# Expert products of a decoder layer: 32-row units with a roaming first quarter, three products a step instead of two

## The chip, the core and the metric

The kernel runs on one core of one Trainium2 chip. Its time is the device time of one execution in microseconds (us). TensorE has an array of 128 by 128 cells; a product takes a stationary tile (its weights, loaded first) and streams a moving tile through it, and may use a part of the array's columns only. TensorE writes to PSUM; VectorE (DVE), ScalarE (ACT) and GpSimd (POOL) do the elementwise work; SyncE (SP) issues most DMAs.

## What is computed

One decoder layer on 1024 tokens of width 1024 in float32: a combined projection, three mixers (RWKV-7, RG-LRU, stick-breaking attention), an output projection, a LayerNorm, and a mixture of 16 experts with two experts a token, then a second LayerNorm. The change concerns the experts:

```python
scores = softmax(x2d @ router_w + router_b)
grouped = scores.reshape(n_tok, 4, 4)
sel = argmax(sum(top_k(grouped, 2)[0], -1), -1)        # one group of four experts
top_vals, top_idx = top_k(cand, 2)                     # two experts of that group
expert_ids = sel * 4 + top_idx
gates = top_vals / sum(top_vals)
...
xb = x2d[tok]
h = silu(xb @ w_gate[e]) * (xb @ w_up[e])              # 1024 -> 512
yb = (h @ w_down[e]) * g[:, None]                      # 512 -> 1024
acc = acc.at[tok].add(yb)
x = layer_norm(ALPHA * x + acc)
```

There are 2048 rows (1024 tokens, two experts each) for 16 experts. How many go to each depends on the data.

## The kernel before

Every engine has its own program, written out by hand in the order in which it runs; semaphores join them. All but the expert stage is straight code. The change is in the plan of the expert stage, its loops and its buffers.

*The plan.* After the router, DVE counts the rows of each expert (`count`, line 1766 on) and lays them out in blocks of 128 rows, one block a round. Before, a block has two halves of `C` = 64 rows for two different experts. The first eight experts are one side, the last eight the other; DVE ranks each side by how many halves its experts need (`halves`, `key`, `rank`, lines 1768 to 1778) and pairs them. A pair takes as many rounds as the larger of its two. `tab` holds the rounds at which pairs begin and which experts they are; `place` is the position of every row. From `place` DVE builds one-hot matrices (lines 1809 to 1813), TensorE turns them into token lists per round (line 1854), and POOL gathers the rows of a round from `x1d` by an indirect DMA into `Xg` and adds its results into `sums` by another (`moe_pool`).

*The rounds.* `moe_pe` loops over the pairs, and in each pair over its rounds, with table reads at each loop's head (line 1910). A round (`body`) has a gate phase and an up phase of 8 steps each, 12 transposes of 128x128 (the next round's rows, lines 2009, and the hidden values, lines 2047 and 2052), and a down phase of 8 steps (2 halves by 4). A step is `two_experts` (line 2016): two products, one for each half of the block, into PSUM partitions 0 to 63 and 64 to 127, with the weights of one expert or the other as the moving operand. fp32 products appear in the trace as two records each, here called passes. ACT and DVE take gate, up and down out of PSUM and turn hidden values and rows for the next products.

*The weights.* An expert has three thirds of 2 MB (gate, up, down). `THIRDS` names five places for a third of both experts of a pair; the SP queue loads them (`load_third`, `moe_sp`), choosing experts by the table, and waits for the products that last used a place. XS, SQ, RK (RW and KB), TT and YT are the large buffers in SBUF that hold them. Three thirds of expert 0 are asked for before the routing.

Of the kernel before, what the change touches and what calls it, by code (L numbers as in the profile page):

```python
# [27 lines left out]
C = 64  # L28
NPAIR = RW_W // P
# [13 lines left out]
NPE = E_N // 2  # L43
MAXR = 2 * S // C + NPE


def wait(e, sem, v):

    if v > 0:
        e.wait_ge(sem, v)  # L50


def layer_kernel(nc, t, out):
    ctx = ExitStack()
    with ctx:
# [24 lines left out]

        RK = sb("RK", [P, RW_T + 6, S])
        RW = RK[:, 0:RW_T, :]
        KB = RK[:, RW_T:RW_T + 6, :]
        YT = sb("YT", [P, KT, S])
        SQ = sb("SQ", [P, 9, S])
        XS = sb("XS", [P, 12, S])
        TT = sb("TT", [P, 3, S])
# [29 lines left out]
        s_w = [sem(f"w_in_loaded{i}") for i in range(4)]  # L117
# [18 lines left out]
        s_xr = [sem(f"x_rows_loaded{i}") for i in range(6)]  # L136
# [10 lines left out]
        s_third = [sem(f"weight_thirds_loaded{k}") for k in range(5)]  # L147
# [1163 lines left out]
        LN2 = [XS[:, 0, :], XS[:, 1, :]]  # L1311
# [16 lines left out]
        tab = small(64).bitcast(I32)  # L1328
        NCOL = MAXR + 1
# [8 lines left out]
        rev4, rev16 = small(G_E), small(E_N)  # L1338
        earlier, rank_of = small(G_E * G_E), small(2 * G_E)
        rank, rank_at, e_iota, half_row = [small(E_N) for _ in range(4)]  # L1340
# [68 lines left out]
        def mixed_sp(e):  # L1409
# [15 lines left out]
            for n in range(3):  # L1425
                load_third(e, n, 0, 0)
# [228 lines left out]
        halves, key, in_order, zero, row_at, row_of = [small(E_N) for _ in range(6)]  # L1655
        rounds, r_end, r_sta = [small(NPE) for _ in range(3)]
        ahead_of, holds, weighed = [YT[:, 1, P * k:P * (k + 1)] for k in range(3)]
        pos_i, pos_h = [YT[:, 1, P * k:P * (k + 1)].bitcast(I32) for k in (3, 4)]
        n_int = small(E_N).bitcast(I32)
        place, place_f, empty = small(2 * NT), small(NCOL), small(NCOL)  # L1660
        place_i, place_b, place_r = [small(2 * NT).bitcast(I32) for _ in range(3)]

# [3 lines left out]
        gate_hot = YT[:, 2, 0:3 * NT * NCOL].bitcast(BF16).rearrange("p (k v c) -> p k v c", v=3, c=NCOL)  # L1666
        gate_bf = YT[:, 2, 3 * NT * NCOL:3 * NT * NCOL + 3 * NT].bitcast(BF16).rearrange("p (v k) -> p v k", v=3)
# [5 lines left out]
        def router_pool(e):  # L1673
# [4 lines left out]
            e.memset(key[:, 0:1], 0.0)  # L1678
# [3 lines left out]
            e.iota(rev16, [[-1, E_N]], base=E_N, channel_multiplier=0, allow_small_or_imprecise_dtypes=True)  # L1682
            e.iota(e_iota, [[1, E_N]], base=0, channel_multiplier=0, allow_small_or_imprecise_dtypes=True)
            e.iota(half_row, [[C, 2], [0, NPE]], base=0, channel_multiplier=0, allow_small_or_imprecise_dtypes=True)

            for n in range(NPE):
                r = NPE - 1 if n == 0 else (n - 1) // 2 if n % 2 else NPE - 1 - n // 2
                e.memset(rank_at[:, n:n + 1], float(r))
                e.memset(rank_at[:, NPE + n:NPE + n + 1], float(r + 1 if n else 0))
# [12 lines left out]
        def router_dve(e):  # L1702
# [51 lines left out]
            for k, oh in enumerate((oh1, oh2)):  # L1754
# [11 lines left out]
            step(e.tensor_scalar_add(n_int, count, float(C - 1)))  # L1766
            step(e.tensor_single_scalar(n_int, n_int, 6, ALU.logical_shift_right))
            step(e.tensor_scalar_max(halves, n_int, 1.0))

            step(e.scalar_tensor_tensor(key[:, 1:], halves[:, 1:], float(E_N), rev16[:, 1:], ALU.mult, ALU.add))  # L1770
            sides = lambda x: x.rearrange("p (s a b) -> p s a b", s=2, b=NPE)
            along = lambda x: x.rearrange("p (s o b) -> p s o b", s=2, o=1).broadcast_to([P, 2, NPE, NPE])
            across = lambda x: x.rearrange("p (s a o) -> p s a o", s=2, o=1).broadcast_to([P, 2, NPE, NPE])
            step(TTo(sides(ahead_of), along(key), across(key), ALU.is_gt))
            step(RED(rank.rearrange("p (s a) -> p s a", s=2), sides(ahead_of), AX.X, ALU.add))
            step(TTo(sides(holds), along(rank), across(rank_at), ALU.is_equal))
            step(TTo(sides(weighed), sides(holds), along(halves), ALU.mult))
            step(RED(in_order.rearrange("p (s a) -> p s a", s=2), sides(weighed), AX.X, ALU.add))
            step(TTo(rounds, in_order[:, 0:NPE], in_order[:, NPE:E_N], ALU.max))
            step(e.tensor_tensor_scan(r_end, rounds, zero[:, 0:NPE], 0.0, ALU.add, ALU.add))  # L1780
            step(TTo(r_sta, r_end, rounds, ALU.subtract))
            step(e.scalar_tensor_tensor(row_at.rearrange("p (s a) -> p s a", s=2), under(r_sta, 2), float(P),
                                        half_row.rearrange("p (s a) -> p s a", s=2), ALU.mult, ALU.add))
            step(TTo(sides(weighed), holds.rearrange("p (s a b) -> p s b a", s=2, b=NPE), along(row_at), ALU.mult))
            step(RED(row_of.rearrange("p (s a) -> p s a", s=2), sides(weighed), AX.X, ALU.add))

            e.wait_ge(s_qp, 2)
            step(e.tensor_copy(pos_i, PS[3][:, 0:NT * E_N]))
            step(e.tensor_single_scalar(pos_h, pos_i, 6, ALU.logical_shift_right))
            step(e.scalar_tensor_tensor(pos, pos_h, float(C), pos_i, ALU.mult, ALU.add))  # L1790
            step(TTo(te(lg), te(pos), under(row_of, NT), ALU.add))
# [4 lines left out]
            step(RED(place, te(k2), AX.X, ALU.add))  # L1796
            step(e.tensor_copy(place_i, place))
            step(e.tensor_single_scalar(place_b, place_i, 7, ALU.logical_shift_right))
            step(e.tensor_single_scalar(place_r, place_i, P - 1, ALU.bitwise_and))

            step(e.tensor_copy(tab[:, 0:NPE], r_sta))
            go(e.tensor_copy(tab[:, NPE:NPE + 1], r_end[:, NPE - 1:NPE]))
            go(e.tensor_scalar_add(tab[:, NPE + 1:NPE + 2], r_end[:, NPE - 1:NPE], -2.0))
            step(TTo(sides(weighed), sides(holds), along(e_iota), ALU.mult))
            step(RED(in_order.rearrange("p (s a) -> p s a", s=2), sides(weighed), AX.X, ALU.add))
            e.tensor_copy(tab[:, E_N:2 * E_N], in_order).then_inc(s_tab, 1)
# [8 lines left out]

# [26 lines left out]
        def router_pe(e):  # L1842
# [16 lines left out]
            for n in range(2 * NT):  # L1859
# [12 lines left out]
        THIRDS = [[[flat(XS[:, 0:4, :])], [flat(SQ[:, 0:4, :])]],  # L1872
                  [[flat(XS[:, 4:8, :])], [flat(SQ[:, 4:8, :])]],
                  [[flat(XS[:, 8:12, :])], [flat(KB[:, 0:4, :])]],
                  [[flat(RW[:, 0:4, :])], [flat(RW[:, 4:8, :])]],
                  [[flat(KB[:, 4:6, :]), flat(TT[:, 0:2, :])], [flat(YT[:, 5:8, :]), SQ[:, 8, :]]]]
        FIN = [XS[:, 2, :], XS[:, 3, :], *[SQ[:, i, :] for i in range(4)], KB[:, 4, :], KB[:, 5, :],
               YT[:, 6, :], YT[:, 7, :]]
        LAST_Y, last_sums = YT[:, 5, :], PS[0]
        last_diag = YT[:, 3, HB:HB + P]  # L1880
        toks_across, same = PS[2][:, HB - P:HB], SQ[:, 8, 0:P]
        Xg, XgT, Yb = YT[:, 0, :], YT[:, 1, :], YT[:, 4, :]
        Sg, Hh, HhT = YT[:, 2, 0:HB], YT[:, 2, HB:2 * HB], YT[:, 3, 0:HB]

        def load_third(e, n, k, x):

            j = n % 3
            w, width = t[("w_gate", "w_upx", "w_down")[j]], (E_F, E_F, D)[j]
            src = (w[x] if isinstance(x, int) else w[bass.ds(x, 1)].rearrange("o a b -> (o a) b"))
            src = src.rearrange("(a p) f -> p a f", p=P)  # L1890
            at = 0
            for piece in THIRDS[n % 5][k]:
                rows = piece.shape[1] // width
                e.dma_start(piece.rearrange("p (a f) -> p a f", f=width), src[:, at:at + rows, :])\
                 .then_inc(s_third[n % 5], 16)
                at += rows

        def third_loaded(n):

            return 16 * (n // 5 + 1) * sum(len(x) for x in THIRDS[n % 5])  # L1900

        def third_cols(n, k, a, size):

            for piece in THIRDS[n % 5][k]:
                if a < piece.shape[1]:
                    return piece[:, a:a + size]
                a -= piece.shape[1]
# [4 lines left out]
        def but_two(e):  # L1912
            return table(e, NPE + 1, MAXR - 2, NPE - 2)

        def ahead(e, *sems):


            for x in sems:
                e.sem_inc(x)

        def moe_sp(e):
            for i in range(4, NT):
                store_x1(e, i)
            wait(e, s_tab, 1)

            for n in range(3 * NPE):
                pair = n // 3
                if n == 3:
                    wait(e, s_acc, 16 * NT)
                    wait(e, s_ys, 16)  # L1930
                if n >= 5:
                    before_it = n - 5
                    r = table(e, before_it // 3 + 1, MAXR, 1)
                    if before_it % 3 == 2:
# [493 lines left out]
```

## Time and profile before

| | us |
|---|---|
| median of 3 runs | 1286.82 |
| lowest and highest run | 1283.96, 1287.33 |
| span of the profiled execution | 1280.2 |
| TensorE busy in it | 1215.6 |
| VectorE, ScalarE, GpSimd busy | 522.0, 377.4, 170.4 |

The span goes from the first to the last instruction of one profiled execution; the page gives no other time of that execution. Times in the rows are us from the span's start, durations us or, where marked, ns. The granted clock is that of TensorE, 1.00 being 2.4 GHz. PEld is the weight load of TensorE, which lies beside its products. The expert rounds run from about 791 to 1265.

### The profile page before, as it was taken

What the parts mean: (1) busy time and instruction counts of PE and PEld (TensorE: products, weight loads), DVE (VectorE), ACT (ScalarE), POOL (GpSimd) and SP (SyncE); (2) the same over time, 40 slices, a digit from 0 to 9 for tenths busy, and PEclk for the clock granted to TensorE, in tenths of its full rate; (3) what the DMA queues carried; (4) which work ended last, traced back from release to release, by engine and by line L of the source; (5) the groups of instructions that cost most, each with busy time, mean ns of one, the idle gap of its engine ahead of it and who ended that gap; (6) DMA issues with size and microseconds to landing.
All of it is one profiled execution on the core that took longest, in us unless ns stands there. A gap on an engine that the chain in (4) does not pass through costs nothing.

```text
span 1280.2 us, 23357 instructions
## 1 busy us (share of the span) xinstructions
PE 1215.6 (95%) x9687; PEld 590.0 (46%) x9688; DVE 522.0 (41%) x893; ACT 377.4 (29%) x575; POOL 170.4 (13%) x232
## 2 busy tenths in 40 slices
PE   8999999999989999998999974999999999999995
PEld 3444444444567777775445542333333333333332
DVE  7266531445178777874354346110101111011147
ACT  0054313334155555555322120111111111111134
POOL 4133200000022211210000000011010101101011
PEclk9999999999999999999999987999999999999998
DMA  5100011100000101001706105977599398759556
GB/s 214 66 33 33 34 49 50 34 27 6 1 3 3 36 4 36 3 4 68 280 1 249 66 33 219 340 245 247 194 306 385 80 366 317 253 191 304 194 168 225
DMA packets 61446, 171.76 MB, mean 134 GB/s; under 512 B 3232, under 2 KB 3360, under 8 KB 61360
## 3 DMA queue, kind: packets, MB, share of 16 engines
q1 hardware_dynamic: 54384, 145.31, 30.2%
q0 software_dynamic: 6976, 25.20, 7.9%
q8 instruction: 66, 1.08, 0.3%
q14 instruction: 20, 0.16, 0.0%
HBM read 145.34 MB, written 25.17 MB: 133 GB/s over the span
## 4 chain that ended last, share of the span: by engine, by line
PE 88%; DVE 5%; ACT 3%; DMA 2%; issue 2%; POOLq 0%; SPq 0%; DVEq 0%; POOL 0%; ACTq 0%
PE PS L2016 33%; PE PS L242 10%; PE PS L1460 8%; PE PS L354 8%; PE PS L363 3%; PE PS L815 3%; PE PS L340 2%; PE PS L1150 2%; PE PS L834 2%; PE PS L1159 2%; PE PS L1169 2%; PE PS L2009 2%; PE PS L1603 1%; PE PS L499 1%; PE PS L890 1%
## 5 line engine op out<-in xcount | busy, mean ns | idle before, releaser
L2016 PE MATMUL PS<-XS,YT 128*64 128x512 f32 x656 | 286.4, 593 | 2.2 <-DMA SQ<-in_w_upx 1.3
L2016 PE MATMUL PS<-SQ,YT 128*64 128x512 f32 x488 | 214.9, 593 | 0.0
L2016 PE MATMUL PS<-RK,YT 128*64 128x512 f32 x672 | 211.1, 593 | 0.0
L2016 PEld LDWEIGHTS PS<-XS,YT 128*64 128x64 f32 x656 | 88.5, 137 | 182.9 <-issue 179.6
L2151 DVE TENSOR_TENSOR YT<-YT,PS 128x256 f32<-128x256 f32 x42 | 15.8, 417 | 260.2 <-PE PS L2016 260.2
L1460 PE MATMUL PS<-SQ,YT 128*128 128x512 f32 x256 | 114.0, 594 | 0.6 <-issue 0.6
L2016 PEld LDWEIGHTS PS<-RK,YT 128*64 128x64 f32 x672 | 65.9, 137 | 74.8 <-issue 74.8
L354 PE MATMUL PS<-XS 128*128 128x512 f32 x224 | 97.4, 593 | 0.0
L1460 PEld LDWEIGHTS PS<-SQ,YT 128*128 128x128 f32 x256 | 47.7, 190 | 56.7 <-issue 56.5
L1983 POOL DMA_INDIRECT sums<-YT,RK x20 | 32.3, 1614 | 294.0 <-DVE YT L2171 294.0
L354 PEld LDWEIGHTS PS<-XS 128*128 128x128 f32 x224 | 42.3, 190 | 54.4 <-issue 53.9
L2016 PEld LDWEIGHTS PS<-SQ,YT 128*64 128x64 f32 x488 | 65.9, 137 | 0.0
L2171 DVE TENSOR_SCALAR YT<-PS,RK 128x512 f32<-128x512 f32 x21 | 15.8, 750 | 122.2 <-PE PS L2016 122.2
L815 PE MATMUL PS<-XS 64*64 64x64 f32 x1920 | 47.8, 226 | 8.0 <-ACT XS L972 6.8
L2095 ACT COPY YT<-PS 128x256 f32<-128x256 f32 x21 | 7.8, 373 | 155.7 <-PE PS L2052 155.7
L2016 PE MATMUL PS<-YT 128*64 128x512 f32 x120 | 53.6, 593 | 0.0
L2104 ACT ACTIVATE YT<-PS,RK 128x512 f32<-128x512 f32 x21 | 14.5, 689 | 124.6 <-PE PS L2016 124.6
L815 PEld LDWEIGHTS PS<-XS 64*64 64x64 f32 x1920 | 36.8, 134 | 24.5 <-ACT XS L972 12.5
L766 POOL COPY XS<-ident 128x384 f32<-128x384 f32 x16 | 11.4, 736 | 247.7 <-PE PS L363 195.4
L1182 ACT COPY XS<-PS 128x512 f32<-128x512 f32 (+3 forms) x72 | 35.2, 489 | 30.1 <-PE PS L1159 29.7
L242 PE MATMUL PS<-XS 128*128 128x512 f32 x96 | 43.3, 593 | 0.0
L242 PE MATMUL PS<-SQ,YT 128*128 128x512 f32 x96 | 43.3, 593 | 0.0
(433 smaller groups left out, 1917.7 us busy)
## 6 DMA issues: line engine op xcount, KB each, us to landing
RK<-in_w_down SPq DMA_DIRECT2D x6, 2048.0 KB
XS<-in_w_in SPq DMA_DIRECT2D x21, 512.0 KB, 3.2
XS<-in_w_gate SPq DMA_DIRECT2D x5, 2048.0 KB
XS<-in_w_upx SPq DMA_DIRECT2D x5, 2048.0 KB
XS<-in_w_down SPq DMA_DIRECT2D x5, 2048.0 KB
RK<-in_w_gate SPq DMA_DIRECT2D x5, 2048.0 KB
SQ<-in_w_gate SPq DMA_DIRECT2D x4, 2048.0 KB
RK<-in_w_upx SPq DMA_DIRECT2D x4, 2048.0 KB
```

Source lines behind the costliest of these rows:

```text
L242: m = e.matmul(quarter(p, i), left[:, k * P:(k + 1) * P], right[:, k, :], start=k == 0, stop=k == 3)
L340: m = e.matmul(PS[n][:, half * HB:(half + 1) * HB], XS[:, 8 + n, kt * P:(kt + 1) * P], XS[:, kt, half * HB:(half + 1) * HB], start=kt == 0 ...
L354: m = e.matmul(acc[:, half * HB:(half + 1) * HB], XS[:, 8 + n % 4, kt * P:(kt + 1) * P], XS[:, kt, half * HB:(half + 1) * HB], start=kt == ...
L363: m = e.matmul(acc[:, 0:SBA_W], XS[:, kt, i * P:(i + 1) * P], wv[:, kt, :], start=kt == 0, stop=kt == KT - 1)
L815: ins = e.matmul(acc[to, 3 * n * C:(3 * n + 1) * C], left, right, start=True, stop=True)
L834: ins = e.matmul(block64(RB(2 * (lv % 2)), q, n), block64(M1, q, n), block64(U_, q, n), start=True, stop=True)
L1150: ins = e.matmul(Z[:, hh, 0:w], SQ[h, g, i * P:(i + 1) * P], SQ[h, 3 + g, lo:hi], start=True, stop=True)
L1159: ins = e.transpose(PS[1][:, k * P:(k + 1) * P], E2[u % 2][:, hh, k * P:(k + 1) * P], ident[:, :])
L1182: e.copy(AT2[u % 2][:, hh, 0:w], PS[1][:, 0:w]).then_inc(s_bt, 1)
L1460: ins = e.matmul(PS[i % 2][:, half * HB:(half + 1) * HB], YT[:, kt, i * P:(i + 1) * P], WO[kt][:, half * HB:(half + 1) * HB], start=kt == ...
L1983: e.indirect_dma_start(sums, bass.IndirectOffsetOnAxis(put_tok, 0), Yb, None, compute_op=ALU.add)\
L2016: ins = e.matmul(acc[r, :], rows[:, r], third_cols(n, k, at, HB), start=start, stop=stop)
```

## The change

Blocks are now laid out in units of `U` = 32 rows. The experts come in a fixed order (`TURN`: the first of each group, then the second of each). Every expert has at least one round of its own, up to four units a round; a unit left over is put into the first quarter (rows 0 to 31) of one of the next rounds, up to two experts later, or, when three units are together, into a round of its own. So the weights of the first quarter roam: they are those of the round's expert or of one of the two before it. Each step is `three_blocks`: a product for rows 0 to 31 with the roaming expert's weights, whose address TensorE computes in a register, one for rows 32 to 63 and one for rows 64 to 127, both with the round's expert.

There are 16 loops, one an expert. The weights are in ten slots of one third each (`HOLD`), addressed in one tensor `ALL` that spans the buffers; each third is one DMA with a fixed expert number. Five thirds are asked for before the routing and five more before the table is there. The plan on DVE is another one: scans in place of the ranking, and a longer computation of each row's position. Buffers of single rows and of the last normalization have moved. `tab` is written after the one-hots, and the largest number of rounds is 32 instead of 40.

```diff
+U = 32
-NPE = E_N // 2
-MAXR = 2 * S // C + NPE
+TURN = [g * G_E + j for j in range(G_E) for g in range(E_G)]
+MAXR = 32
+SLOTS = 10
...
-            step(e.scalar_tensor_tensor(key[:, 1:], halves[:, 1:], float(E_N), rev16[:, 1:], ALU.mult, ALU.add))
...
+            step(e.tensor_scalar_max(whole, quads, 1.0))
+            step(e.scalar_tensor_tensor(left, whole, -4.0, units, ALU.mult, ALU.add))
+            step(e.tensor_scalar_max(left, left, 0.0))
+            go(e.tensor_tensor_scan(whole_sum, whole, zero, 0.0, ALU.add, ALU.add))
+            step(e.tensor_tensor_scan(left_sum, left, zero, 0.0, ALU.add, ALU.add))
+
+            step(e.scalar_tensor_tensor(thirds_i, left_sum, 43.0, tail, ALU.mult, ALU.add))
+            step(e.tensor_single_scalar(extra, thirds_i, 7, ALU.logical_shift_right))
+            go(e.scalar_tensor_tensor(lag[:, 1:], extra, -3.0, left_sum, ALU.mult, ALU.add))
+            step(TTo(r_end[:, 1:], whole_sum, extra, ALU.add))
...
+        HOLD = [AT_XS, AT_XS + 4, AT_XS + 8, AT_SQ, AT_SQ + 4, AT_RW, AT_RW + 4, AT_KB, AT_KB + 4, AT_SQ + 8]
...
+        def load_third(e, n):
+
+            j, at = n % 3, HOLD[n % SLOTS] * S
             w, width = t[("w_gate", "w_upx", "w_down")[j]], (E_F, E_F, D)[j]
...
+            e.dma_start(ALL[:, at:at + 4 * S].rearrange("p (a f) -> p a f", f=width),
+                        w[TURN[n // 3]].rearrange("(a p) f -> p a f", p=P)).then_inc(s_third[n % SLOTS], 16)
...
         def moe_sp(e):
-            for i in range(4, NT):
+            for i in range(4, NT - 1):
                 store_x1(e, i)
+            wait(e, s_op, NT)
+            for n in (3, 4):
+                load_third(e, n)
+            store_x1(e, NT - 1)
+            wait(e, s_xg, 16)
+            wait(e, s_acc, 16 * NT)
+            wait(e, s_ys, 16)
+            for n in range(5, SLOTS):
+                load_third(e, n)
             wait(e, s_tab, 1)
...
+            for n in range(SLOTS, 3 * E_N):
+                released(n - SLOTS)
+                load_third(e, n)
...
-        def two_experts(e, acc, rows, n, at, start, stop):
-
-            for k, r in enumerate(DIAG):
-                ins = e.matmul(acc[r, :], rows[:, r], third_cols(n, k, at, HB), start=start, stop=stop)
...
+        def three_blocks(e, acc, rows, n, at, roam, start, stop):
+
+            here = HOLD[n % SLOTS] * S + at
+            for r in (slice(0, U), slice(U, 2 * U), slice(2 * U, P)):
+                right = ALL[:, here:here + HB] if r.start else ALL[:, bass.ds(roam + at, HB)]
+                ins = e.matmul(acc[r, :], rows[:, r], right, start=start, stop=stop)
             return ins
...
-            for pair in range(NPE):
-                if pair == NPE - 1:
...
+            before = [None, None]
+            for expert in range(E_N):
+                if expert == E_N - 1:
                     e.wait_ge(s_same, 4)
                     e.matmul(toks_across, ones, last_diag, start=True, stop=True).then_inc(s_samep, 1)
-                with e.Fori(table(e, pair, MAXR), table(e, pair + 1, MAXR, 1)) as i:
-                    body(i, pair)
+                own = table(e, T_USED + expert, MAXR + 2) if expert else None
+                with e.Fori(table(e, T_END + expert, MAXR), table(e, T_END + expert + 1, MAXR, 1)) as i:
+                    body(i, expert, [i < x for x in (own, before[0]) if x is not None])
+                before = [own, before[0]]
```

On TensorE, the head of the first pair's loop and the first step of its gate phase stand like this before. Names are the tensors written and read, the size is that of the output; TENSOR_LOAD and ISA are reads of `tab` and work on registers:

```order
L1910 TENSOR_LOAD RK [waits block_table_ready]
L1910 ISA x2
L1910 TENSOR_LOAD RK
L1910 ISA x2
L2071 UNCONDITIONAL_BRANCH
L2030 REGISTER_ALU [waits weight_thirds_loaded0]
L2016 MATMUL PS<-XS,YT 64x512 [waits hidden_done_2,xgT_dve,xgT_act]
L2016 MATMUL PS<-SQ,YT 64x512
```

Now, at the head of the second expert's loop:

```order
L1904 TENSOR_LOAD RK
L1904 ISA x2
L1904 TENSOR_LOAD RK
L1904 ISA x2
L1904 TENSOR_LOAD RK
L1904 ISA x2
L2083 UNCONDITIONAL_BRANCH
L2039 REGISTER_ALU [waits w_in_or_weight_thirds_loaded3]
L2024 ISA [waits hidden_done_2,xgT_dve,xgT_act]
L2024 MATMUL PS<-ALL,YT 32x512 x2
L2024 MATMUL PS<-ALL,YT 64x512
L2024 ISA
```

Each step had two products of 64 output rows, by expert from XS and from SQ; it now has a register instruction, two products of 32 output rows (x2) and one of 64.

On SP's queue, from the last rows of normalized tokens (`x1d`, `sums`) on, it was:

```order
L1404 DMA x1d<-RK 128x1024 [waits norm1_dve]
L1405 DMA sums<-RK 128x1024
L1910 TENSOR_LOAD RK [waits block_table_ready]
L1910 ISA x2
L1894 ISA
L1894 DMA SQ<-in_w_gate 128x8x512
L1910 TENSOR_LOAD RK [waits block_rows]
L1910 ISA x2
```

and it is now:

```order
L1895 DMA ALL<-in_w_gate 128x8x512 [waits mixed_in_psum]
L1895 DMA ALL<-in_w_upx 128x8x512
L1409 DMA x1d<-RK 128x1024 [waits norm1_dve]
L1410 DMA sums<-RK 128x1024
L1895 DMA ALL<-in_w_down 128x4x1024 [waits y_stored,sums_initialized,block_rows]
L1895 DMA ALL<-in_w_gate 128x8x512
L1895 DMA ALL<-in_w_upx 128x8x512
L1895 DMA ALL<-in_w_down 128x4x1024
L1895 DMA ALL<-in_w_gate 128x8x512
```

Two thirds (the second expert's gate and up) stand ahead of the last store of rows, and the thirds after them no longer wait for the table.

## Rows read from the trace of the kernel before

**Rows 1.** The page's busy times and its chain by line.

```profile
PE 1215.6 (95%) x9687; PEld 590.0 (46%) x9688; DVE 522.0 (41%) x893; ACT 377.4 (29%) x575; POOL 170.4 (13%) x232
...
PE PS L2016 33%; PE PS L242 10%; PE PS L1460 8%; PE PS L354 8%; PE PS L363 3%; PE PS L815 3%; PE PS L340 2%; PE PS L1150 2%; PE PS L834 2%; PE PS L1159 2%; PE PS L1169 2%; PE PS L2009 2%; PE PS L1603 1%; PE PS L499 1%; PE PS L890 1%
```

**Rows 2.** The page's groups: line, engine, out<-in, xcount, busy us, mean ns, idle.

```profile
L2016 PE MATMUL PS<-XS,YT 128*64 128x512 f32 x656 | 286.4, 593 | 2.2 <-DMA SQ<-in_w_upx 1.3
...
L2151 DVE TENSOR_TENSOR YT<-YT,PS 128x256 f32<-128x256 f32 x42 | 15.8, 417 | 260.2 <-PE PS L2016 260.2
```

**Rows 3.** Timeline of TensorE: start us, length, operation; stage start and down phases.

```profile
790.93 0.61 PE L2016 MATMUL PS<-XS,YT 128*64 128x512 f32 x1 [0.90 <-DVE YT L2136]
...
808.02 0.64 PE L2016 MATMUL PS<-XS,YT 128*64 128x512 f32 x1
...
942.90 1.94 PE L2016 MATMUL PS<-RK,YT 128*64 128x512 f32 x8
...
1258.18 7.09 PE L2016 MATMUL PS<-RK,YT 128*64 128x512 f32 x32
```

**Rows 4.** Waits of TensorE, 791 to 1265: total us, times, longest.

```profile
PE PS L2016 <- DMA SQ<-in_w_upx: 1.3, 1, 1.3
PE PS L2016 <- DVE YT L2136: 0.9, 1, 0.9
```

**Rows 5.** Stretches: us, TensorE busy, granted clock, DMA share, GB/s.

```profile
200.00:500.00 300.00, 289.16 (x3873) 1.00 0.05 16
...
791.00:811.00 20.00, 18.74 (x90) 1.00 1.00 385
812.00:1254.00 442.00, 442.00 (x2124) 1.00 0.74 251
```

**Rows 6.** Timeline of TensorE inside a round, gate, up, transposes.

```profile
926.05 0.59 PE L2016 MATMUL PS<-XS,YT 128*64 128x512 f32 x1
926.05 0.59 PE L2016 MATMUL PS<-SQ,YT 128*64 128x512 f32 x1
926.48 0.59 PE L2016 MATMUL PS<-XS,YT 128*64 128x512 f32 x1
...
940.64 0.59 PE L2016 MATMUL PS<-XS,YT 128*64 128x512 f32 x1
...
941.17 0.66 PE L2009 MATMUL PS<-ident,YT 128*128 128x128 f32 x4
```

**Rows 7.** Timeline of TensorE, projections, with a change to 64x64 tiles.

```profile
60.11 3.60 PE L242 MATMUL PS<-XS 128*128 128x512 f32 x8
63.54 3.60 PE L242 MATMUL PS<-SQ,YT 128*128 128x512 f32 x8
67.07 3.65 PE L514 MATMUL PS<-RK,lru_w 64*64 64x512 f32 x16
70.65 3.70 PE L242 MATMUL PS<-XS 128*128 128x512 f32 x8
74.19 1.02 PE L242 MATMUL PS<-SQ,XS 128*128 128x512 f32 x2
```

**Rows 8.** Weight loads of TensorE at the down phase's beginning.

```profile
942.89 0.20 PEld L2016 LDWEIGHTS PS<-RK,YT 128*64 128x64 f32 x4 [0.17 <-issue]
943.38 0.14 PEld L2016 LDWEIGHTS PS<-RK,YT 128*64 128x64 f32 x2 [0.28 <-issue]
943.81 0.14 PEld L2016 LDWEIGHTS PS<-RK,YT 128*64 128x64 f32 x2 [0.28 <-issue]
```

**Rows 9.** Timeline of VectorE, last residual and planning.

```profile
753.95 1.22 DVE L1358 SCALAR_TENSOR_TENSOR RK<-RK,PS 128x1024 f32<-128x1024 f32 x1 [7.49 <-PE PS L1460]
...
770.23 0.17 DVE L1766 TENSOR_SCALAR RK<-PS 128x16 int32<-128x16 f32 x1
770.43 0.17 DVE L1767 TENSOR_SCALAR RK<-RK 128x16 int32<-128x16 int32 x1
...
778.07 0.83 DVE L1809 TENSOR_TENSOR YT<-RK 128x656 bf16<-128x656 int32 x1
```

More of the change, by code:

```diff
@@ L1337, in layer_kernel @@
         last_rows = small(2).bitcast(U32)
-        rev4, rev16 = small(G_E), small(E_N)
+        rev4 = small(G_E)
         earlier, rank_of = small(G_E * G_E), small(2 * G_E)
-        rank, rank_at, e_iota, half_row = [small(E_N) for _ in range(4)]
         NORM_D, NORM_A = 6, 3
@@ L1654, in layer_kernel @@
         c8 = [small(NT) for _ in range(3)]
[L1655 to L1659, printed above, removed]
+        zero, tail, whole, left, left_sum, whole_sum, n_own, packed, of_expert = [small(E_N) for _ in range(9)]
+        n_int, units, quads, thirds_i, extra = [small(E_N).bitcast(I32) for _ in range(5)]
+        edges, lag = small(2 * E_N + 3), small(E_N + 1)
+        r_end, r_used = edges[:, 0:E_N + 1], edges[:, E_N + 1:2 * E_N + 2]
         place, place_f, empty = small(2 * NT), small(NCOL), small(NCOL)
         place_i, place_b, place_r = [small(2 * NT).bitcast(I32) for _ in range(3)]
+        at_pos, at_own, at_lag, at_first, at_96, at_row96, at_over, at_units = [
+            YT[:, 6, 2 * NT * k:2 * NT * (k + 1)].bitcast(I32) for k in range(8)]
+        at_past, at_fixed, at_roam, at_diff, at_base = [YT[:, 6, 2 * NT * k:2 * NT * (k + 1)] for k in range(8, 13)]
         row_hot = YT[:, 3, :].bitcast(BF16)
@@ L1779, in router_dve @@
[L1779 to L1784, printed above, removed]
@@ L1785, in router_dve @@
-            step(RED(row_of.rearrange("p (s a) -> p s a", s=2), sides(weighed), AX.X, ALU.add))
+            step(e.tensor_scalar_add(n_int.rearrange("p (j g) -> p j g", j=G_E), count.rearrange("p (g j) -> p j g", j=G_E),
+                                     float(U - 1)))
+            go(e.tensor_single_scalar(units, n_int, 5, ALU.logical_shift_right))
+            step(e.tensor_single_scalar(quads, n_int, 7, ALU.logical_shift_right))
+            step(e.tensor_scalar_max(whole, quads, 1.0))
@@ L1787, in router_dve @@
             e.wait_ge(s_qp, 2)
[L1788 to L1791, printed above, removed]
+            step(e.scalar_tensor_tensor(te(lg), te(PS[3][:, 0:NT * E_N]), 4096.0, under(of_expert, NT), ALU.mult, ALU.add))
             both = lambda x: x.rearrange("p (k m) -> p k m", k=2)
@@ L2011, in xg_transposes, with roaming @@
                 ins.then_inc(s_xgp, 1)
-        def two_experts(e, acc, rows, n, at, start, stop):
-            for k, r in enumerate(DIAG):
-                ins = e.matmul(acc[r, :], rows[:, r], third_cols(n, k, at, HB), start=start, stop=stop)
+        def roaming(e, n, behind):
+            if not behind:
+                return HOLD[n % SLOTS] * S
+            here, one, two = [HOLD[(n - back) % SLOTS] * S for back in (0, 3, 6)]
+            start = here + behind[0] * (one - here) + (behind[1] * (two - one) if len(behind) > 1 else 0)
+            places = (here, one, two)[:1 + len(behind)]
+            return nc.s_assert_within(start, min(places), max(places),
+                                      skip_runtime_bounds_check_because="a sum of steps from slot to slot")
+        def three_blocks(e, acc, rows, n, at, roam, start, stop):
[3 more added lines that the diff above has]
+                ins = e.matmul(acc[r, :], rows[:, r], right, start=start, stop=stop)
             return ins
@@ L2025, in moe_pe, with body @@
             e.wait_ge(s_tab, 1)
-            def body(i, pair):
-                n = 3 * pair
-                e.wait_ge(s_third[n % 5], third_loaded(n))
+            def body(i, expert, behind):
+                n = 3 * expert
+                roam = [roaming(e, n + j, behind) for j in range(3)]
+                e.wait_ge(s_third[n % SLOTS], third_loaded(n))
                 e.wait_ge(s_ta, i + 1)
```

164 lines of the change are left out of this document (71 added, 93 removed).

## The prediction

> **What bounds the kernel now.** I read the page's busy times and its chain first: TensorE is busy 95% of the span, and a third of the whole span is on line 2016 in the chain that ended last, the expert products, with no other line above 10% [rows 1]. That line's groups come next: every product takes a 128x64 stationary tile against 128x512 moving, in records of 0.59 us, and the DVE product of line 2151 runs 42 times, two per round, so the expert stage made 21 rounds [rows 2]; the other groups of line 2016 differ in the weights' buffer alone. The timeline of TensorE then gives the round. The down phase of the first round begins at 808.02, that of the seventh at 942.90, that of the last at 1258.18: 22.48 us a round up to the seventh, (1258.18 - 808.02) / 20 = 22.51 on the mean [rows 3]. Loop and table reads between pairs of experts lie in that interval and don't show. TensorE waits 2.2 us in the whole stage, 1.3 of them for a weight load and 0.9 for VectorE, both once [rows 4]. The stage has the full clock, and the DMA engines are 74% busy after its first 20 us [rows 5]. So the stage is TensorE's own products, back to back, from 790.93 to 1265.1 (the last down phase starts at 1258.18 and holds 16 passes of 0.43): 474 us.
>
> What a product costs stands in the starts [rows 6]. The two products of one step (the left and the right 64 columns, from XS and from SQ) start at 926.05 both, then at 926.48 both, and so on: they run side by side, each in two records (passes) of 0.43 us. A step is 0.857 us, and 24 steps (8 gate, 8 up, 8 down) are 20.57 of the 22.48.
>
> What a change of the array's tile costs is the row that decides. Eight passes of 128x128 tiles take 60.11 to 63.54, 3.43 us, when eight more of that shape follow; 63.54 to 67.07, 3.53 us, when 64x64 tiles follow; those take 67.07 to 70.65, 3.58 for eight passes side by side; the next eight of 128x128 take 70.65 to 74.19, 3.54 [rows 7]. Leaving a shape costs 0.10 us, entering one 0.05 with 64 columns and 0.11 with 128: the weights of the first pass are then loaded in the open. In the round it is the same: the last pass of the up phase starts at 940.64, the first 128x128 transpose at 941.17, 0.53 later instead of 0.43 [rows 6]; and the first weight load of the down phase is 0.49 before the next pass's, against 0.43 between later ones [rows 8]. Within one shape I find no such gap.
>
> **The change part by part.** *Fewer rounds.* A round is now a group of 128 rows of one expert, with 32-row leftovers of up to two earlier experts in the first quarter. The reference's router on its inputs gives the experts 152, 119, 104, 105, 110, 149, 154, 139, 105, 135, 115, 145, 135, 130, 129 and 122 rows. The old plan over 64-row halves makes 3+3+2+3+2+3+2+3 = 21 of them, as the trace has. The new plan: every expert has one own round, nine have a leftover unit of 32, three units fill one round, and the tail adds nothing: 16 + 3 = 19. At the old cost of a round that is 2 x 22.5 = 45 us less.
>
> *Each step is three products instead of two,* two with a 128x32 tile and one with 128x64. This is what decides. If shapes can't stand in the array together, the pair of 32 columns runs (two passes, 0.857), the array empties, the 64-column product runs (0.857), and empties again. Two exits at 0.095 (rows 6 and 7 show 0.10, rounded) and two entries, 0.053 for 64 columns and, in proportion to the columns of the two that rows 7 show, 0.027 for 32, which is an estimate: 1.714 + 0.19 + 0.08 = 1.984 us a step. The rest of a round is 22.48 - 20.57 = 1.91, of which two entries and two exits of the products, 0.30, are in the new step already: 1.61. A round is then 24 x 1.984 + 1.61 = 49.2 us and the stage 19 x 49.2 = 935 instead of 21 x 22.48 = 472: +463. Bounds of this cost: nothing at all for the changes of shape, only one after the other, 19 x (24 x 1.714 + 1.61) = 812, +340; everything side by side, 19 x 22.48 = 427, -45. I take the middle value's full price, since every change of shape in the trace pays it, both ways.
>
> The row [rows 7] shows a price for each change of shape, but not whether tiles of two shapes in different columns could overlap, since there the shapes always share columns. The Trainium skill's page TensorEngine Tiling (Array Packing), section Key Properties, says that changing the tiling mode, and not just the tile, drains the TensorE; the trace agrees with the 0.10 us of each exit. By that rule the step is the 1.98 us above.
>
> *Register work.* From the second expert on each step has one register instruction ahead of its first product, for the roaming address, and each expert three table reads instead of one pair's two. Before, the table reads and the branch at each pair's end lie under the queued products (22.48 us with them and without) [rows 3]. The new instructions lie under products that are slower; cost 0, and if that cover were gone at most the space of one weight load's start per step, inside the range.
>
> *Weights.* The same 16 experts are loaded once each, as 48 thirds of 2 MB into ten slots. Five thirds are asked for before the routing is done, so that the single wait of 1.3 us on a weight load [rows 4] goes. After the first 20 us the transfers moved 251 GB/s over the stage and 385 in its first 20 us [rows 5]. At 49 us a round an expert's 6.3 MB and the 1 MB of rows need 150 GB/s: hidden. Two thirds are now ahead of the last store of normalized rows on SP's queue: 4 MB at 385 GB/s are 11 us from 753.95, over before the rows are done at 770.3 [rows 9].
>
> *Planning on VectorE.* From 770.23 to 778.07, 30 operations lie on the path to the one-hots [rows 9]. Now there are 37, but only three of them on 128 elements a partition or more instead of 15; 24 dependent small ones at 0.21 us (770.23 to 770.43), 10 overlapped ones at 0.08, and the wide ones at 0.33 to 0.46, make 7.1 instead of 7.8, and the one-hots over 33 columns instead of 41 save another 0.3: -1. The table is written later, after the one-hots, under TensorE's wait for the gather.
>
> *The end.* From the last product at 1265.1 to the end of the span at 1280.2 lie 15 us of final rows, stores and normalization. None of it is edited but for its buffers. The two waits for weight slots ahead of final loads fall in the last rounds, and longer rounds cover more: 0, within 3 either way.
>
> Sum against the profiled span of 1280.2: 463 - 1.3 - 1 = +461, 1741. The page doesn't show what lies around the span; the median of the runs, 1286.8, is 6.6 above it, and I keep that: 1748 us.
>
> **The rivals.** (1) *Side by side.* If three products in disjoint columns run together whatever their tiles, the step stays 0.857 and the two rounds are gain. For it: the 64-column pairs overlap fully [rows 6]. Against it: every change of shape has its gap. 1286.8 - 45 - 1.3 - 1 = 1240. It ends on the other side, faster; the point is whether the 64-column product starts within 0.1 us of the 32-column ones. In this case an expert needs 7.3 MB in 22.5 us, 326 GB/s, under the 385 of rows 5, so loads add 0 to 20 us: 1240 to 1260. The skill's page TensorE: Matmul & The Clock Gate, section Part 3, gives a span of one product's duration and about 4 ns for each further tile, measured with three column tiles of one width; by that the time would be this rival's.
>
> (2) *Three streams.* The array takes mixed tiles, but three fp32 moving streams come at the rate of two: the step is 1.5 x 0.857 = 1.286, a round 24 x 1.286 + 1.91 = 32.8, the stage 623, +151: 1436. No row shows three streams with 128 rows; two streams run at the rate of one [rows 6, 7].
>
> (3) *Pass by pass.* Each pass, not each product, changes the shape: four changes a step, 1.714 + 4 x 0.095 + 2 x 0.08 = 2.25, the stage 19 x 55.7 = 1058, +586: 1871. Against it: a product's two passes are one instruction of the program.
>
> (4) *The clock falls.* With a part of the array in use and 0.1 us gaps the granted clock could go to 1.2 GHz for part of the stage; all of it would add over 800 us. The stages of 64x64 tiles from 200 to 500 us, with smaller products and more changes, held 1.00 [rows 5], so I give it little.
>
> (5) *The plan makes another number of rounds.* Each round more or less is 49 us under my forecast, 22.5 under rival 1. The old plan's count came out as the trace has it, so this is unlikely.
>
> **How the numbers follow.** One after the other, as forecast: 0.86, and 0.81 of it within 1690 to 1810. The low end is half the price for the changes of shape, 1.714 + 0.135 a step, 46.0 a round, 874, 1687; the high end 0.1 us more a step, 51.6 a round, 980, 1793, and something for the end. Rival 1: 0.08. Rival 2: 0.03. Rivals 3 to 5 together 0.03. About 0.3% is what a measurement of this kernel can tell from no change: faster 0.08, same 0.01, slower 0.91.
>
> **What would show it.** In the changed kernel's timeline the 64-column product should start about 0.98 us after the two 32-column ones and these about 1.01 us after it; right after a switch the first records should be longer by 0.03 to 0.05. Down phases should come every 49 us, 19 of them, with the clock at 1.00, SP's waits for TensorE longer, and DMA below half busy. If all three products of a step start within 0.1 us, the forecast is wrong and rival 1 decides; steps 1.29 us long say rival 2. If the rounds are 49 us and the sum isn't, look at the count of rounds and at the stage's start near 790.

## The result

The changed kernel takes 1747.37 us (median of 4 runs, 1746.32 to 1749.23) against 1287.07 for the kernel before on the same chip: the ratio is 1.359, 95% interval 1.356 to 1.362. It is slower by 460 us. The span of its profiled execution is 1744.6 us.

The page's busy times, chain and two of its groups, which answer to [rows 1] and [rows 2] (line 2016 is now 2024, line 2151 is 2164):

```profile
PE 1681.9 (96%) x10384; PEld 597.1 (34%) x10384; DVE 514.9 (30%) x891; ACT 369.5 (21%) x565; POOL 162.5 (9%) x209
...
PE PS L2024 52%; PE PS L247 7%; PE PS L1465 6%; PE PS L359 6%; PE PS L368 2%; PE PS L820 2%; PE PS L345 2%; PE PS L1155 2%; PE PS L839 2%; PE PS L1164 1%; PE PS L1174 1%; PE PS L2005 1%; PE PS L504 1%; PE PS L1608 1%; PE PS L895 1%
...
L2024 PE MATMUL PS<-ALL,YT 128*32 128x512 f32 (+2 forms) x2736 | 906.6, 609 | 1.3 <-DVE YT L2149 0.9
...
L2164 DVE TENSOR_TENSOR YT<-YT,PS 128x256 f32<-128x256 f32 x38 | 14.3, 418 | 565.8 <-PE PS L2024 565.8
```

TensorE has gone from 1215.6 to 1681.9 us busy, and its line of products from 33% to 52% of the span in the chain that ended last. The VectorE product runs 38 times instead of 42: 19 rounds, as the plan was worked out. The three other engines have slightly less to do than before. The one new wait of TensorE is 0.6 us for gathered rows, just ahead of the stage; the products themselves take the time.

TensorE's weight loads in the changed kernel, four starts in a row at the down phase of the second round (start, length, operation; xcount gathers what runs together):

```profile
872.67 0.15 PEld L2024 LDWEIGHTS PS<-ALL,YT 128*32 128x32 f32 x4 [0.19 <-issue]
873.66 0.19 PEld L2024 LDWEIGHTS PS<-ALL,YT 128*64 128x64 f32 x2 [0.84 <-issue]
874.66 0.14 PEld L2024 LDWEIGHTS PS<-ALL,YT 128*32 128x32 f32 x4 [0.81 <-issue]
875.65 0.19 PEld L2024 LDWEIGHTS PS<-ALL,YT 128*64 128x64 f32 x2 [0.84 <-issue]
```

This is the whole result. At 872.67 the loads for the two 32-column products begin, at 873.66 those for the 64-column one, at 874.66 the next step's pair. The pair holds the array 0.99 us, the wide product 1.00, and a step is 1.985 us. In the kernel before both products of a step start together and the next pair 0.43 us later, two such passes a step [rows 6].

The timeline of TensorE at the stage's start, at the first and the last down phase and after the last product:

```profile
789.82 1.05 PE L2024 MATMUL PS<-ALL,YT 128*32 128x512 f32 x4 [0.91 <-DVE YT L2149]
...
823.29 1.05 PE L2024 MATMUL PS<-ALL,YT 128*32 128x512 f32 x4
...
1713.85 15.95 PE L2024 MATMUL PS<-ALL,YT 128*32 x48
1730.81 1.52 PE L2091 MATMUL PS<-XS 128*128 128x512 f32 x3 [1.01 <-DVE XS L2184]
```

The down phases are (1713.85 - 823.29) / 18 = 49.48 us apart, against 22.51 in [rows 3]. The stage begins 1.1 us earlier than in [rows 3]. Its last pass starts at 1729.2 and, counted at 0.43 us as the 1265.1 of the kernel before was, ends at 1729.6. From there to the end are 15.0 us, 15.1 before. So the stage grew from 474.2 to 939.8 us, the start gave 1.1 back, and the end nothing: 465.6 - 1.1 - 0.1 = 464.4, the difference of the spans.

Two stretches (length, TensorE busy, granted clock, DMA share, GB/s), beside [rows 5]:

```profile
core 0: us, PE busy (x), PEclk, DMA share, GB/s
810.00:1700.00 890.00, 889.60 (x2810) 1.00 0.38 121
790.00:810.00 20.00, 20.00 (x62) 1.00 1.02 400
```

TensorE is busy for 889.60 of 890 us at the full granted clock, and the transfers have fallen from 251 to 121 GB/s. TensorE waits for no weight load any more.

### The profile page after: what moved, and what is told of

The parts are those of the page before. It is cut to its first block, busy times and chain, and to the rows that moved or that the text cites. A ratio compares the mean times of both kernels' runs of the same rounds, so it can differ in the third digit from the quotient of the medians.

```text
span 1744.6 us, 25025 instructions
## 1 busy us (share of the span) xinstructions
PE 1681.9 (96%) x10384; PEld 597.1 (34%) x10384; DVE 514.9 (30%) x891; ACT 369.5 (21%) x565; POOL 162.5 (9%) x209
## 4 chain that ended last, share of the span: by engine, by line
PE 92%; DVE 3%; ACT 2%; issue 1%; DMA 1%; POOLq 0%; SPq 0%; DVEq 0%; POOL 0%; ACTq 0%
PE PS L2024 52%; PE PS L247 7%; PE PS L1465 6%; PE PS L359 6%; PE PS L368 2%; PE PS L820 2%; PE PS L345 2%; PE PS L1155 2%; PE PS L839 2%; PE PS L1164 1%; PE PS L1174 1%; PE PS L2005 1%; PE PS L504 1%; PE PS L1608 1%; PE PS L895 1%
## 5 line engine op out<-in xcount | busy, mean ns | idle before, releaser
L2024 PE MATMUL PS<-ALL,YT 128*32 128x512 f32 (+2 forms) x2736 | 906.6, 609 | 1.3 <-DVE YT L2149 0.9
L2024 PEld LDWEIGHTS PS<-ALL,YT 128*32 128x32 f32 (+1 forms) x2736 | 152.9, 116 | 741.3 <-issue 740.1
L2103 ACT ACTIVATE YT<-PS 128x512 f32<-128x512 f32 x19 | 11.3, 597 | 261.5 <-PE PS L2024 261.5
L247 PE MATMUL PS<-SQ,XS 128*128 128x512 f32 x96 | 43.2, 592 | 0.0
L1225 DVE TENSOR_TENSOR_SCAN TT<-XS,begin 128x127 f32<-128x127 f32 (+3 forms) x48 | 39.2, 833 | 9.1 <-ACT XS L1207 8.9
L368 PE MATMUL PS<-XS 128*128 128x384 f32 x128 | 41.6, 486 | 0.0
L1164 PE MATMUL PS<-ident,XS 128*128 128x128 f32 x216 | 38.9, 289 | 0.9 <-DVE XS L1244 0.5
L1174 PE MATMUL PS<-XS,SQ 128*64 128x128 f32 x432 | 38.2, 288 | 0.2 <-ACT XS L1187 0.2
```

What stands on the lines that cost most here:

```text
L247: m = e.matmul(quarter(p, i), left[:, k * P:(k + 1) * P], right[:, k, :], start=k == 0, stop=k == 3)
L368: m = e.matmul(acc[:, 0:SBA_W], XS[:, kt, i * P:(i + 1) * P], wv[:, kt, :], start=kt == 0, stop=kt == KT - 1)
L1164: ins = e.transpose(PS[1][:, k * P:(k + 1) * P], E2[u % 2][:, hh, k * P:(k + 1) * P], ident[:, :])
L1174: ins = e.matmul(PS[1][h, HB + (i % 4) * P:HB + (i % 4 + 1) * P], SV[:, tiles[k], g * P + hh * HD:g * P + (hh + 1) * HD], AT2[u % 2][:, hh ...
L1225: e.tensor_tensor_scan(R[:, 0:w - 1][:, ::-1], keep[:, 1:w][:, ::-1], begin[:, HB - w + 1:HB][:, ::-1], 0.0, ALU.mult, ALU.max).then_inc(s ...
L2024: ins = e.matmul(acc[r, :], rows[:, r], right, start=start, stop=stop)
```

## The experiments

Eight kernels were run, four at a time beside the kernel before on the same chip. All times in this section are medians. "Before" is 1286.61 us for the kernels with four products of 32, with fixed addresses, sorted by shape and with two products of 64, and 1285.70 for the others.

**Four products of 32 columns.**

```diff
-            for r in (slice(0, U), slice(U, 2 * U), slice(2 * U, P)):
+            for r in [slice(q, q + U) for q in range(0, P, U)]:
```

> The changed kernel with four products of 32 columns a step in place of 32, 32 and 64: every product of a step then has a tile of the same shape, and nothing else changes. Theory (two shapes can't stand in the array together): all four run side by side, the step is 0.86 us, 19 rounds of 22.5 to 22.7 us, 1240 us (1235 to 1255). Rival (more than two products with 128 rows don't run side by side, whatever their shape): two and two, 1.71 us a step, 19 x (24 x 1.71 + 1.9) = 816 for the stage, about 1630 us.

Measured: 1245.86 us, ratio to before 0.968 (0.966 to 0.971). Its weight loads, in the same columns as above:

```profile
870.12 0.16 PEld L2024 LDWEIGHTS PS<-ALL,YT 128*32 128x32 f32 x4 [0.27 <-issue]
870.54 0.16 PEld L2024 LDWEIGHTS PS<-ALL,YT 128*32 128x32 f32 x4 [0.27 <-issue]
870.97 0.16 PEld L2024 LDWEIGHTS PS<-ALL,YT 128*32 128x32 f32 x4 [0.27 <-issue]
```

Four loads, four passes, every 0.43 us: four products with 128 rows and 32 columns, with the weights of one or two experts as moving operands, run side by side as two of 64 do in [rows 6]. So neither the number of products nor that of the streams costs anything; two shapes in the array do. With one line the changed kernel goes from 36% slower to 3% faster than before. It is 6 us above the value worked out for it; the last pair of experiments looks for these 6 us.

**Fixed addresses, the old plan, three products.** The kernel before with one edit:

```diff
-            for k, r in enumerate(DIAG):
+            for k, r in ((0, slice(0, 32)), (0, slice(32, C)), (1, slice(C, P))):
```

> The kernel before, with its 21 rounds of two experts, fixed addresses and its old loading of weights, but each step's product of the first 64 columns issued as two of 32. Theory (shape): the step is 1.98 us as in the changed kernel, a round 24 x 1.985 + 1.61 = 49.25, 21 rounds 1034 instead of 472, 1849 us (1835 to 1860). Rival (the register instructions, the roaming address, the loops by expert or the new slots cost the time): about 1287 us, since none of them is here.

Measured: 1847.97 us, ratio 1.436 (1.432 to 1.440). The timeline of TensorE, at the stage's start and at the first and the last of 21 down phases:

```profile
796.49 1.05 PE L2016 MATMUL PS<-XS,YT 128*32 128x512 f32 x4 [0.91 <-DVE YT L2136]
797.47 1.07 PE L2016 MATMUL PS<-SQ,YT 128*64 128x512 f32 x2
798.47 1.05 PE L2016 MATMUL PS<-XS,YT 128*32 128x512 f32 x4
...
829.97 1.05 PE L2016 MATMUL PS<-XS,YT 128*32 128x512 f32 x4
...
1817.56 1.63 PE L2016 MATMUL PS<-RK,YT 128*32 128x512 f32 x5
```

The same 0.98 and 1.00 us alternate here, with fixed addresses, two experts and the old loads. The rounds are (1817.56 - 829.97) / 20 = 49.38 us. So the split into 32, 32 and 64 makes the whole loss by itself: none of the other parts of the change is in this kernel.

**The same products, sorted by shape.** `three_blocks` was given an argument `part` (0: the two of 32 columns, 1: the one of 64):

```diff
-                for kt in range(KT):
+                for part in range(2):
+                    for kt in range(KT):
...
-                for half in range(2):
+                for part, half in ((0, 0), (0, 1), (1, 0), (1, 1)):
```

> The changed kernel with the same products in another order: in the gate and the up phase first all sixteen of 32 columns, then the eight of 64; in the down phase first the sixteen of 32 of both halves, then the eight of 64. Six changes of shape a round in place of some 50. Theory: products of two shapes still run one after the other, 24 x 1.714 = 41.1, but the changes are nearly gone: 41.1 + 1.6 + 3 x 0.27 = 43.6 us a round, 5.9 less than 49.45, 19 rounds 111 us less: 1636 us (1625 to 1650). That splits the loss into 21 us a round for one after the other and 6 for the changes. Rival (the changes are the whole cost, and tiles in other columns overlap when no change is pending between them): 23 to 24 us a round, 1250 to 1265 us.

Measured: 1639.48 us, ratio 1.274 (1.271 to 1.277). The first and the last down phase:

```profile
819.68 1.05 PE L2024 MATMUL PS<-ALL,YT 128*32 128x512 f32 x4
...
1608.88 0.62 PE L2024 MATMUL PS<-ALL,YT 128*32 x2
```

(1608.88 - 819.68) / 18 = 43.84 us a round.

**Every second step turned round.**

```diff
-            for r in (slice(0, U), slice(U, 2 * U), slice(2 * U, P)):
+            thin = [slice(0, U), slice(U, 2 * U)]
+            wide = [slice(2 * U, P)]
+            for r in wide + thin if turned else thin + wide:
```

> The changed kernel with every second step turned round (64 columns first, then 32 and 32), so that two steps meet in the same shape: 26 runs of one shape in the products of a round in place of 48, against 6 when ordered by shape. Theory (each run of a shape costs one exit and one entry, about 0.135 us on the mean, and shapes never overlap): 41.1 + 26 x 0.135 + 1.85 = 46.5 us a round, 19 rounds 56 us less than 49.45 gives: 1691 us (1685 to 1697). Rival (a fixed cost per step, from the third product or its register instruction): no change, 1747.

Measured: 1688.13 us, ratio 1.313 (1.309 to 1.317). Its weight loads:

```profile
873.27 0.14 PEld L2026 LDWEIGHTS PS<-ALL,YT 128*64 128x64 f32 x1 [0.29 <-issue]
874.22 0.14 PEld L2026 LDWEIGHTS PS<-ALL,YT 128*32 128x32 f32 x4 [0.81 <-issue]
874.68 0.12 PEld L2026 LDWEIGHTS PS<-ALL,YT 128*32 128x32 f32 x2 [0.31 <-issue]
875.11 0.12 PEld L2026 LDWEIGHTS PS<-ALL,YT 128*32 128x32 f32 x2 [0.31 <-issue]
876.06 0.19 PEld L2026 LDWEIGHTS PS<-ALL,YT 128*64 128x64 f32 x2 [0.84 <-issue]
```

Where wide follows wide, or thin follows thin, the next pass is loaded 0.43 us after the last; where the shape changes (873.27 to 874.22, 875.11 to 876.06), 0.95 us after the last load: the load of the new shape comes only after the two passes of 0.43 us are over, and 0.09 later. The first and the last down phase:

```profile
821.38 0.62 PE L2026 MATMUL PS<-ALL,YT 128*32 128x512 f32 x2
...
1656.47 0.62 PE L2026 MATMUL PS<-ALL,YT 128*32 x2
```

(1656.47 - 821.38) / 18 = 46.39 us a round.

Counted as changes of shape between products inside a round (the expectation counted runs of one shape instead, 48, 26 and 6), the three orders have 47, 24 and 5, and the rounds take 49.48, 46.39 and 43.84 us: 3.09 / 23 = 0.134 and 2.55 / 19 = 0.134 us a change. Extended to no change this gives 43.84 - 5 x 0.134 = 43.17, and 24 steps of 1.714 us are 41.14 of it. So the 26.97 us that a round lost (49.48 - 22.51) fall into 20.6 for the two shapes one after the other (24 x 0.857), 6.3 for 47 changes, and 0.1 for the rest.

**Two products of 64 columns.** The plan, the loops, the loads and the roaming address of the changed kernel, with the old division of the array:

```diff
-            for r in (slice(0, U), slice(U, 2 * U), slice(2 * U, P)):
+            for r in DIAG:
```

> The changed kernel with two products of 64 columns a step, the first of them with the roaming weights: rows 32 to 63 of a block are computed with the roaming expert's weights instead of their own, which leaves out their right products. Plan, 19 rounds, register work and loading stay. Theory: 1240 us (1235 to 1250), 22.5 to 22.6 us a round: the plan is worth its 45 us and the roaming address costs nothing. If register work or the loads cost something, it shows here as rounds longer than 22.48 or waits for weights.

Measured: 1239.81 us, ratio 0.963 (0.961 to 0.966). The first and the last down phase:

```profile
807.50 0.65 PE L2024 MATMUL PS<-ALL,YT 128*64 128x512 f32 x2
...
1216.57 0.65 PE L2024 MATMUL PS<-ALL,YT 128*64 x2
```

(1216.57 - 807.50) / 18 = 22.73 us a round. The plan alone is worth 47 us, and its address arithmetic, its 16 loops and its ten slots take back only 0.2 us a round. TensorE waits 2.4 us in this kernel for gathered rows, 0.13 a round; rounds without such a wait take 22.55 to 22.58 us, 0.1 more than 22.48.

**No roaming address.**

```diff
-                right = ALL[:, here:here + HB] if r.start else ALL[:, bass.ds(roam + at, HB)]
+                right = ALL[:, here:here + HB]
```

> The changed kernel with the first product's weights at a fixed address, the round's own expert: the products of roaming rows are left out in favour of wrong ones, and the register instruction of each step is gone. Theory: register work costs only the 0.1 us at the head of the down phase and as much at the head of the gate phase, where nothing is queued: 0.2 us a round, 3.8 in all, 1743 to 1744 us, with rounds of 49.25. Rival (it costs something in every step): 24 x 0.05 us or more a round, 1725 or less.

Measured: 1748.27 us, ratio 1.360 (1.355 to 1.364): no gain in the runs, and not the 1743 to 1744 that was expected. Its first and last down phase:

```profile
826.13 0.62 PE L2024 MATMUL PS<-ALL,YT 128*32 128x512 f32 x2
...
1715.03 0.62 PE L2024 MATMUL PS<-ALL,YT 128*32 128x512 f32 x2
```

(1715.03 - 826.13) / 18 = 49.38 us a round against 49.48. The register work costs 0.1 us a round, half of what was expected, 1.8 us in all. It lies at the head of the down phase: the first product there starts 0.29 us after the last transpose has started with the register work, and 0.20 after it without; inside the phases the passes of both kernels are equally far apart. The runs don't show it: this kernel's stage began at 792.6 in its profile and that of the changed kernel at 789.8, in code that is the same.

**The head of a loop.** The kernel with four products of 32 once more, and beside it the same with two table reads at each loop's head:

```diff
+            begin = 0
             for expert in range(E_N):
...
-                with e.Fori(table(e, T_END + expert, MAXR), table(e, T_END + expert + 1, MAXR, 1)) as i:
+                end = table(e, T_END + expert + 1, MAXR, 1)
+                with e.Fori(begin, end) as i:
                     body(i, expert, [i < x for x in (own, before[0]) if x is not None])
+                begin = end
```

> The kernel with four products of 32 columns once more, beside the next one on the same chip: 1246 us, with 0.47 us idle at each of 15 loop heads.

> Four products of 32 columns, and at each loop's head two table reads in place of three: a loop begins at the register that ended the one before. One read with its register work is 0.72 us of the 2.9 us between the last step's register instruction and the next loop's first. Theory (with 16 instructions a step the queue ahead of TensorE holds half as much time as with 8, so that the loop head no longer lies under it): the 0.47 us at 15 heads go, 7 us: 1239 us (1237 to 1242). Rival (the gap comes from fetching code at the branch, or from weights that aren't there): 1246 as before.

Measured: 1246.38 us (1244.33 to 1248.90), ratio 0.969 (0.966 to 0.971), with three reads, and 1239.37 us (1237.51 to 1240.41), ratio 0.964 (0.961 to 0.966), with two. In the earlier run with three reads this is what TensorE does where one expert's loop ends and the next begins:

```profile
833.54 2.33 PE L2024 MATMUL PS<-ALL,YT 128*32 x20
836.13 1.45 PE L2024 MATMUL PS<-ALL,YT 128*32 x9 [0.25 <-issue]
```

Products pause at a loop's head. The waits of TensorE with three reads (us in total, times, longest):

```profile
PE PS L2024 <- issue: 3.9, 14, 0.4
...
PE PS L2005 <- DMA YT<-x1d,RK: 0.9, 3, 0.6
```

and with two:

```profile
PE PS L2005 <- DMA YT<-x1d,RK: 2.7, 4, 0.8
...
PE PS L2024 <- issue: 0.2, 1, 0.2
```

The 3.9 us in 14 places have gone, and 7.0 us of the time. A pause costs more than the wait that the profile gives for it. Passes come every 0.43 us, but the profile draws each 0.59 us long, so that the first 0.16 us of a pause don't show as idle. At the head shown above the four passes before the pause start at 835.26 to 835.28 and the next at 836.13: 0.85 us instead of 0.43, where the wait reads 0.25. Added up this way the 14 pauses of the later run with three reads are 6.0 us, and with two reads there is none. In the profiles the stage's first and last pass are 436.2 us apart with three reads and 431.1 with two, though the kernel with two waits 1.8 us more for gathered rows. Rounds that begin at a loop's head take about 23.1 us with three reads and 22.6 with two, unless they wait for gathered rows; 22.6 is what the rounds inside a loop take. So 5 of the 7 us are placed in the stage; the other 2 between the medians are not placed.

Was the branch's code late instead? Taking a read away shortens the head in either case, so the edit alone doesn't tell. The trace does: at the head shown, TensorE's sequencer is never without an instruction for more than 0.15 us between the branch (833.23) and the first weight load after it (836.10). There is no hole in which code could have been missing.

First and last down phase with two reads:

```profile
806.54 0.64 PE L2024 MATMUL PS<-ALL,YT 128*32 128x512 f32 x4
...
1215.53 0.64 PE L2024 MATMUL PS<-ALL,YT 128*32 x4
```

22.72 us a round, as with two products of 64. This kernel is the fastest of all, 46 us (3.6%) less than before, and it leaves nothing of the computation out.

## Why the prediction was right

**The forecast was 1748 us, in 1690 to 1810; measured 1747.4.** Its mechanism, one shape after the other with a price for each change, is what the trace shows and what the experiments isolate. Point by point:

- *What bounds the kernel.* Right. The stage was TensorE's products, and stayed so.
- *19 rounds.* Right (x38 of two a round), and their gain is real: 47 us in the kernel with two products of 64, against 45 worked out for the rounds and 47 with the start and the lost wait.
- *The step.* Worked out as 1.984 us from the gaps in [rows 7] and [rows 6], with an estimate of 0.027 us for entering a 32-column shape. Measured 1.985: the passes of a step start 0.453, 0.529, 0.480 and 0.523 us after one another, where 0.429 is the distance inside one shape. So 0.024 us go into entering 32 columns, 0.100 into leaving them, 0.051 into entering 64 and 0.094 into leaving them. The price per change, 0.135 on the mean of the two directions, came out as 0.134 from the three orders.
- *The round.* 49.2 worked out, 49.48 measured. The working took two entries and two exits of the old round out of its rest, 0.30 us. There is only one of each among them, since the gate phase follows the down phase in the same shape: 0.15 should have been taken out, and the round is 24 x 1.984 + 1.76 = 49.38, which is what the two kernels without a roaming address show (49.38 both). This slip is 2.8 us over 19 rounds.
- *Register work at no cost.* Nearly: 0.1 us a round, 1.8 in all. It stood in no term of the sum. Under the fast division of the array it was not free at all: with four products a step, doing three reads at a loop's head instead of two costs 7 us. The argument "the reads lie under the queued products" came from rows with two products a step [rows 3]; it held for the changed kernel, and doesn't hold for four.
- *Weights, planning, end.* The wait of 1.3 us went and the end is unchanged. The planning came out as worked out: from the count to the one-hots VectorE takes 7.09 us (770.03 to 777.12) where it took 7.84 (770.23 to 778.07 in [rows 9]), and from the count to the stage's first product lie 19.8 us instead of 20.7. That is 0.9 of the 1.1 us by which the stage began earlier. The other 0.2 had passed before the planning and is chance, for what lies ahead of it moves by several us between profiled executions.
- *From the span to the run.* 1744.6 measured for the span, 1741 worked out: 4 too low. The new rounds were set 4.8 too short (935 against 939.8), by the two reasons above, and the old stage 0.9 too short (472 and the wait of 1.3 against 474.2), which takes some of it back. The median lay 6.9 above the profiled span before and only 2.8 above it after; 6.6 had been carried over. In each run of the changed kernel and of the experiments the time is 1.8 to 2.0 us above the same execution's span. So most of the 6.6 wasn't something around the span that goes over to another kernel, but a profiled execution that was faster than the median. That the forecast hits the median within 1 us is luck: these two errors against each other.
- *The rivals.* Side by side (1240) is refuted for 32, 32 and 64, and is what four of 32 and two of 64 do. Three streams is refuted, as far as the moving operands come from one or two experts: four products run at full rate, and the step is 1.985 us long and not 1.286. Pass by pass is refuted by the weight loads: two changes a step, not four. The clock stayed at 1.00.

VectorE's first operation after the count and the first of the one-hots, in the changed kernel:

```profile
770.03 0.17 DVE L1768 TENSOR_SCALAR RK<-PS 128x16 int32<-128x16 f32 x1
...
777.12 0.71 DVE L1817 TENSOR_TENSOR YT<-RK 128x528 bf16<-128x528 int32 x1
```

What was argued and not shown ahead of the result, that shapes in disjoint columns don't overlap, is now shown by three kernels: the one with four products of 32, where one shape alone brings the overlap back; the kernel before with the split alone; and the order sorted by shape, where the price of the changes is nearly gone and 20.6 us a round remain.

## What to carry to other kernels

Before an array is divided, look at the tiles' shapes and not only at whether their columns are disjoint: in these runs (fp32, 128 rows, 32 and 64 columns) only products of one shape ran side by side, and four of 32 columns were as good as two of 64. Where a change of shape can't be avoided, sort the products so that there are few of them: a gap of about 0.1 us in the trace between shapes is the sign. More and smaller products a step can also uncover register work that was hidden: the same three reads at a loop's head left 0.4 us of waits with two products of 64 a step, and 3.9 with four of 32.

## What the runs showed of the hardware

- Products of 128x32 and of 128x64 tiles in different columns never overlapped in any of the five kernels that mix them, whatever the order: at every change of shape the first pass of the new one starts 0.52 us or more after the last pass of the old, whose share is 0.43. In the changed kernel the second shape starts 0.98 to 1.00 us after the first. The Trainium skill's page TensorEngine Tiling (Array Packing), section Key Properties, says that a change of mode drains the TensorE; the trace agrees, with 0.09 to 0.10 us from the last pass's 0.43 to the first load of the new shape.
- At 1.00 granted clock a change costs 0.094 to 0.100 us to leave a shape and 0.024, 0.051 or, by [rows 7], 0.11 us to enter one of 32, 64 or 128 columns. For 32 and 64 the mean is 0.134 us a change, from three orders of the same products.
- Four fp32 products with 128 rows each and up to two different moving operands ran at the rate of one, 0.43 us a pass. The Trainium skill's page TensorE: Matmul & The Clock Gate, section Part 3, gives a span of one product's duration and some 4 ns a tile. The trace agrees for tiles of one shape (four passes together are 0.64 us long in the lines above, where the profile draws a single one 0.59 us long), and disagrees for tiles of two shapes, by 1.1 us a step (1.985 against 0.857).
- Three table reads with their register work on TensorE (0.30 us each for the read, 0.64 and 0.73 from one read's start to the next) were all but hidden with 8 weight loads and products a step (0.4 us of waits in all) and hidden with 12. With 16 a step, products paused at 14 or 15 loop heads, for 0.4 us each. That the number of instructions ahead of TensorE decides it fits these three cases; no run varies it by itself.
- Not explained: in identical code ahead of the stage, its start moved between 789.8 and 794.8 us among the kernels with the new plan, and between 790.9 and 796.5 among the two with the old, from one profiled execution to another. And why shapes exclude each other inside the array wasn't asked; only that they do.
